# The front of RWKV tile 0 between the attention's units, in a two-layer trunk of attention, pooling, RWKV and experts

## The chip, the cores and the metric

The kernel runs on one core of a Trainium2 chip. The metric is the device time of one execution in microseconds. Three runs of the kernel before took 2276.37, 2271.18 and 2276.42 us; the median is 2276.37 us.

## What is computed

Two layers of a trunk on 256 latent and 256 context tokens of width 1024, in float32. Each layer mixes tokens in three ways side by side (multi-head latent attention, windowed pooling, RWKV-7 in both directions), multiplies the concatenation by `w_out` and then runs a mixture of 64 experts. The change touches the attention, the pooling, and what RWKV prepares for each token tile ahead of its scan.

```python
def mla_attend(q_nope, q_pe, k_nope, k_pe, v):
    s = jnp.einsum('bqhd,bkhd->bhqk', q_nope, k_nope) + jnp.einsum('bqhr,bkr->bhqk', q_pe, k_pe)
    pr = jax.nn.softmax(s.astype(jnp.float32) * MLA_SCALE, axis=-1).astype(v.dtype)
    return jnp.einsum('bhqk,bkhd->bqhd', pr, v)

def rwkv_prepare(z, p):
    B, L, _ = z.shape
    z = token_shift(z, p['rwkv_mu'])
    r, k, v, w_f, w_b, a_f, a_b, g_in = _split(z, RWKV_SPLITS)
    g = jax.nn.sigmoid(g_in) @ p['rwkv_g2']
    ...
    for d, (w_lo, a_lo) in enumerate(((w_f, a_f), (w_b, a_b))):
        log_w = -jax.nn.softplus(-(p['rwkv_w0'][d] + jnp.tanh(w_lo) @ p['rwkv_w2'][d])) - 0.5
        decay = jnp.exp(-jnp.exp(log_w.astype(jnp.float32)))
        a = jax.nn.sigmoid(p['rwkv_a0'][d] + a_lo @ p['rwkv_a2'][d])
        k_d = k * (1 + (a - 1) * p['rwkv_k_a'])
```

Latents attend to all 512 tokens, the context to its own 256. In layer 1, the last, only the two latent tiles are queries.

## The kernel before

The tokens lie in four tiles of 128 (two of latents, two of context). All five engines have programs written by hand, in order, tied by semaphores; a `Seen` counter gives each wait its number. There is no scheduler: the order of the source is the order on the engine. `end_phase` (its drain is L184) drains an engine, counts it in and waits until all five have come; `arrive` drains and counts in without a wait.

**Attention.** A unit is one head of one query tile: 32 in layer 0 (16 with 512 keys, 16 with 256), 16 in layer 1. For each unit PE turns the probabilities (four or two transposes, L979), issues the score of the unit after next (`score`, L958), and multiplies the turned probabilities of the unit before with the values (`attend`, L969). DVE copies the turned probabilities out of PSUM (`copy_probs`, L1938) and takes the row maximum of the unit after next and negates it (`maximum`, L1928 and L1929); after each tile it scales the output by the sums (`scale_out`, L1944 and L1945). ACT takes the exponential with its row sum (L1532). Scores stand in three PSUM banks in turn (`SCORE_BANK`, 0, 1 and 6), turned probabilities in banks 2 and 3, outputs in 4 and 5. All engines then meet in `end_phase`; SP has a load of five rows of `w_out` behind it (L708).

**Pooling** (`pooled`, from L994): for each of four channel groups, and for each pair of tiles, a product with the window matrix (L1006) into bank 0 or 1, a copy by ACT (`differences`, L1542), a product with the group's weights (L1000); DVE scales the result (`pool_out`, L1965). Layer 0 has eight groups, layer 1 four.

**The front of an RWKV tile** (`front`, PE from L1019, DVE from L1976, ACT in `low_rank` to `arrays_turned`) makes the arrays of one tile: PE shift products (L1026), DVE `zs` (L1983 to L1985), ACT low-rank tanh (L1554 to L1558), PE transposes (L1031, L1033), ACT copies (L1564, L1566), PE low-rank products (L1038), DVE bias sum (L1999), ACT tanh (L1572), DVE (L2003 to L2014, with a root by POOL, L2372), PE cumulative sums and gate (L1043 to L1048), ACT exponentials (L1579 to L1588), DVE products (L2017 to L2023), PE transposes in two halves (L1059), ACT copies into `arrT` and `RQT` (L1594, L1597). It uses banks 6 and 7. For tiles 1 to 3 its steps are given between the steps of the tile before. For tile 0 it runs behind the attention, its steps given alternately with the pooling groups. Behind it the matrices of tile 0 start (L1120 to L1126), which DVE masks (L2047 to L2056).

Later in the layer ACT makes a table `iota_e` (L1665) and squares of the output product (L1659).

## Time and profile before

| | |
|---|---|
| median of three runs | 2276.37 us (2271.18 to 2276.42) |
| span of the profiled execution | 2278.5 us; the profile gives no other time of it |
| PE busy | 1911.9 us, 84% |
| PE weight loads busy | 1113.7 us, 49% |
| DVE, ACT, POOL busy | 766.6 (34%), 359.6 (16%), 404.8 us (18%) |
| attention, layer 0 and layer 1 | 254.9 to 315.3 us, 1392.7 to 1435.4 us |
| attention's end to first RWKV matrices | 31.3 us, 31.4 us |

Busy times are shares of the whole span, over stages with different limits: the experts' stage takes most of it and moves most of the 570 MB. For a change in the attention and behind it one reads the stretches of those stages: which engine is full in them, and what ended each wait. DVE is VectorE, ACT ScalarE, POOL GpSimd, SP the engine that issues the loads. A PE row of the timeline merges matrix products of one line; its length runs until the last result is out, so rows overlap, and the distance of two starts tells what PE was held for. A float32 product has two records, a transpose one. PEclk is the granted clock as a share of 2.4 GHz.

### The profile page before, as it was taken

How to read it: one execution, taken by the hardware profiler on the slowest of the kernel's cores; microseconds unless marked ns; L12 is line 12 of the kernel's file. 1: busy time of each engine (PE TensorE's matmuls, PEld its weight loads, DVE VectorE, ACT ScalarE, POOL GpSimd, SP SyncE). 2: the span in 40 equal slices, each digit the busy share in tenths (PEclk: the TensorE clock that was granted, in tenths of full speed). 3: DMA queues.
4: the chain of work that ended last, by engine and by line, in shares of the span. 5: the costliest groups of instructions: out<-in, count | busy, mean ns of one | idle time of the engine just before them, and what ended most of it. 6: DMA issues, size and time to landing. Idle time of an engine off the chain costs nothing.

```text
span 2278.5 us, 41320 instructions
## 1 busy us (share of the span) xinstructions
PE 1911.9 (84%) x15973; PEld 1113.7 (49%) x15973; DVE 766.6 (34%) x1642; ACT 359.6 (16%) x796; POOL 404.8 (18%) x601
## 2 busy tenths in 40 slices
PE   5998898888989998989895889788879888888782
PEld 3444566664564444444442455566554444444441
DVE  4102366745561111111112823566471111111114
ACT  0002332321211111111110013232111111111110
POOL 0000001100022322232231000011012323233321
PEclk9999899998979999999997898899869999999996
DMA  9884010003069999999996720100348999999994
...
DMA packets 136381, 569.65 MB, mean 250 GB/s; under 512 B 24932, under 2 KB 35284, under 8 KB 102336
## 3 DMA queue, kind: packets, MB, share of 16 engines
...
## 4 chain that ended last, share of the span: by engine, by line
PE 47%; DMA 24%; SPq 11%; DVE 11%; issue 3%; ACT 3%; POOL 0%; POOLq 0%; DVEq 0%; ACTq 0%; PEldq 0%
DMA arena<-in_exp_w_up_dram 20%; PE pb L893 7%; SPq L733 7%; PE pb L1393 7%; PE pb L1396 4%; SPq L736 4%; PE pb L1073 3%; DMA arena<-in_ada_w_dram 2%; PE pb L1412 2%; PE pb L835 2%; PE pb L958 1%; PE pb L1149 1%; PE pb L924 1%; PE pb L1307 1%; PE pb L969 1%
## 5 line engine op out<-in xcount | busy, mean ns | idle before, releaser
L1396 PE MATMUL pb<-arena 128*64 128x256 f32 x3520 | 423.3, 393 | 89.9 <-DMA arena<-in_exp_w_up_dram 89.3
L1396 PEld LDWEIGHTS pb<-arena 128*64 128x64 f32 x3520 | 268.1, 139 | 219.3 <-issue 109.6
L2327 DVE TENSOR_TENSOR arena<-arena,pb 128x128 f32<-128x128 f32 (+1 forms) x128 | 39.5, 308 | 658.8 <-ACT arena L1733 658.8
L1412 PE MATMUL pb<-arena 128*64 128x512 f32 x880 | 213.1, 604 | 1.6 <-DVE arena L2333 1.6
L893 PE MATMUL pb<-arena 128*128 128x464 f32 (+3 forms) x480 | 185.9, 545 | 3.4 <-ACT arena L1479 3.4
L1393 PE MATMUL pb<-arena 128*128 128x512 f32 x288 | 151.4, 685 | 38.3 <-DMA arena<-in_exp_w_up_dram 35.2
L1733 ACT ACTIVATE arena<-pb 128x128 f32<-128x128 f32 (+1 forms) x128 | 37.7, 295 | 910.9 <-PE pb L1396 706.6
L2317 DVE COPY arena<-pb 128x512 f32<-128x512 f32 x110 | 76.2, 693 | 202.5 <-PE pb L1412 202.5
L893 PEld LDWEIGHTS pb<-arena 128*128 128x128 f32 x480 | 91.6, 194 | 90.9 <-issue 80.2
L2372 POOL TENSOR_TENSOR arena<-arena 128x1 f32<-128x1 f32 (+4 forms) x42 | 31.6, 752 | 579.7 <-DVE arena L1765 317.4
L2430 POOL DMA_INDIRECT arena<-h_rows,arena x110 | 115.1, 1046 | 93.8 <-POOL arena L2423 92.9
L2455 POOL DMA_INDIRECT y_rows<-arena x110 | 112.8, 1026 | 102.3 <-POOL arena L2448 95.4
L2448 POOL COPY arena<-arena 128x1 uint32 x128 | 23.2, 181 | 558.8 <-DVE arena L2317 436.8
L1393 PEld LDWEIGHTS pb<-arena 128*128 128x128 f32 x288 | 61.4, 219 | 116.9 <-issue 114.9
L1412 PEld LDWEIGHTS pb<-arena 128*64 128x64 f32 x880 | 53.5, 135 | 82.9 <-issue 82.6
L1073 PE MATMUL pb<-arena 128*128 128x512 f32 x192 | 90.1, 621 | 3.8 <-ACT arena L1616 2.3
L870 PE MATMUL pb<-arena 128*128 128x128 f32 x256 | 37.9, 296 | 56.9 <-DVE arena L1774 49.0
L2395 POOL TENSOR_TENSOR arena<-arena 128x512 f32<-128x512 f32 x32 | 40.3, 1279 | 221.3 <-DVE arena L2053 210.7
L1386 PE MATMUL pb<-arena 128*128 128x128 f32 x440 | 71.2, 284 | 0.0
L1721 ACT ACTIVATE arena<-pb 128x512 f32<-128x512 f32 x110 | 65.9, 599 | 26.0 <-PE pb L1386 25.8
L1386 PEld LDWEIGHTS pb<-arena 128*128 128x128 f32 x440 | 47.4, 140 | 45.0 <-issue 45.0
L835 PE MATMUL pb<-arena 128*32 128x256 f32 x768 | 50.5, 411 | 20.6 <-DMA arena<-in_ada_w_dram 20.6
...
## 6 DMA issues: line engine op xcount, KB each, us to landing
arena<-in_exp_w_gate_dram SPq DMA_DIRECT2D x128, 1024.0 KB, 13.5
arena<-in_exp_w_up_dram SPq DMA_DIRECT2D x128, 1024.0 KB, 25.2
arena<-in_exp_w_down_dram SPq DMA_DIRECT2D x128, 1024.0 KB, 25.0
...
arena<-in_w_in_dram SPq DMA_DIRECT2D x4, 1920.0 KB, 16.8
```

Of the source, the lines that this page charges most:

```text
L733: sp.dma_start(ring_gu[:, j, m], A[nm][l, bass.ds(e, 1)].rearrange("a (p k) n -> p (a k) n", p=P)).then_inc(S.w_gu_in[j], 16)
L736: sp.dma_start(ring_dn[:, j], A["exp_w_down"][l, bass.ds(e, 1)].rearrange("a (k p) n -> p (a k) n", p=P)).then_inc(S.w_dn_in[j], 16)
L835: last = mm(pb[32 * g:32 * g + 32, 2 + r % 2, 0:256], cs[:, k, :], w[:, k - ks[0], g * 256:(g + 1) * 256], start=(k == 0), stop=(k == KD - 1))
L893: last = mm(pb[:, 4 + n % 4, 0:wn], hT[:, k, i * P:(i + 1) * P], w_in[:, k, w0:w0 + wn], start=(k == 0), stop=(k == KD - 1))
L1073: last = mm(pb[:, Y_BANK[i % 2] + c, :], mixT[:, i % 2, k, :], w_out(k)[:, c * 512:(c + 1) * 512], start=(k == 0), stop=(k == KD - 1))
L1386: last = tr(pb[:, 0, k * P:(k + 1) * P], gx[:, j, k * P:(k + 1) * P], ident)
L1393: last = mm(pb[:, 2 + j % 2, :], gT[:, j % 2, k, :], ring_gu[:, j, :, k, :], start=(k == 0), stop=(k == KD - 1))
L1396: last = mm(pb[f * FEW:(f + 1) * FEW, 2 + j % 2, 0:FF], gT_few[:, j % 2, k, :], ring_gu[:, j, :, k, f * P:(f + 1) * P], start=(k == 0), st ...
L1412: last = mm(pb[c * FEW:(c + 1) * FEW, 5, :], aT_few[:, j % 2, k, :], w, start=(k == 0), stop=(k == 1))
L2317: last = V.tensor_copy(yx[:, j % 4, 0:512], pb[:, 5, :])
L2430: nc.gpsimd.indirect_dma_start(gx[:, j, 0:512], None, h_dram.rearrange("n (a d) -> (n a) d", a=2), bass.IndirectOffsetOnAxis(ap=idx_now[:, ...
L2455: nc.gpsimd.indirect_dma_start(y_dram.rearrange("n (a d) -> (n a) d", a=2), bass.IndirectOffsetOnAxis(ap=sl, axis=0), yx[:, j, 0:512], Non ...
```

## The change

- The front of tile 0 is no longer run behind the attention. Its first step on PE (shift products) comes right behind the first two scores; its other steps are given between units, after the units that the tables `FRONT_PE`, `FRONT_ACT` and `FRONT_DVE` name, one step each. The parameters are waited for inside the front of tile 0. DVE's last part is cut into three steps for tile 0.
- Scores take turns in two banks, 0 and 1, since the front uses bank 6.
- The turned probabilities of odd units are copied by ACT, one unit later in its program, right behind the next unit's exponential; DVE copies even units only. `probsT_ready` becomes two semaphores.
- Behind the attention PE, ACT, DVE and POOL `arrive` instead of `end_phase`; SP still waits for all. Pooling then runs alone.
- The copies of tile 0 into `RQT` are made from `arrT` behind the pooling. POOL's first root of a tile 0 moves ahead of the `arrive`.
- `probs`, `mrow`, `rsum`, `rinv`, `tmp`, `st` and `arrT` lie elsewhere in SBUF, so that the front writes nothing that the attention still reads.
- ACT's `iota_e` comes two or three steps later. In the second pass over crowded experts, a branch that this data does not take, two semaphores become one.

```diff
-        SCORE_BANK = (0, 1, 6)
+        SCORE_BANK = (0, 1)
...
+        FRONT_PE = {3: 1, 4: 1, 8: 1, 13: 1, 15: 1}
+        FRONT_ACT = {3: 1, 5: 1, 7: 1, 10: 1, 12: 1, 15: 1, 17: 1}
+        FRONT_DVE = {0: 1, 1: 1, 5: 1, 7: 1, 8: 1, 10: 1, 12: 1}
...
+                def attend(u):
+
+                    i, h = units[u]
+                    a, b = keys(i)
+                    pe.wait_ge(probsT_ready[u % 2], copied[u % 2] + u // 2 + 1)
...
+                score(0)
+                score(1)
+                ahead = front(0)
+                next(ahead)
+                for u, (i, h) in enumerate(units):
...
+                    if u >= 1:
+                        attend(u - 1)
+                    if u in FRONT_PE:
+                        next(ahead)
+                attend(len(units) - 1)
...
+                pe.wait_ge(att_ready, seen(att_ready, 2))
+                arrive(pe, "pe")
...
-                ahead = front(0)
-                pooling = pooled()
-                for stage in range(5):
-                    next(ahead)
-                    if stage < 4:
-                        for _ in range(2):
-                            next(pooling, None)
-                for _ in pooling:
+                for _ in pooled():
                     pass
...
+                ahead = first_front()
+                for u, (i, h) in enumerate(units):
...
+                    ac(probs[:, u % 2, 0:nk], pb[:, SCORE_BANK[u % 2], 0:nk], ACT.Exp, bias=mrow[:, u % 2:u % 2 + 1], scale=MLA_SCALE,
+                       accum_out=rsum[:, i, h:h + 1]).then_inc(probs_ready, 1)
+                    if u % 2 == 0 and u > 0:
+                        copy_probs(u - 1)
+                    if u in FRONT_ACT:
+                        next(ahead, None)
+                copy_probs(len(units) - 1)
...
-                ac(iota_e, c_("iota")[:, 0:FEW].rearrange("p (s a) -> p s a", a=1).broadcast_to([P, FEW, E]), ACT.Copy)
...
+                    else:
+                        ac(iota_e, c_("iota")[:, 0:FEW].rearrange("p (s a) -> p s a", a=1).broadcast_to([P, FEW, E]), ACT.Copy)
...
+                for u, (i, h) in enumerate(units):
+                    if u % 2 == 0:
+                        copy_probs(u)
+                    if u + 2 < len(units):
+                        maximum(u + 2)
+                    if h == 2 and i >= 1:
+                        scale_out(i - 1)
+                    if u in FRONT_DVE:
+                        next(ahead, None)
```

Three places show how the tables order the work. First PE in the attention. Before, one unit follows another:

```order
L979 MATMUL pb<-arena 128x128 x4
L958 MATMUL pb<-arena 128x512
L969 MATMUL pb<-arena 128x64 x4
L979 MATMUL pb<-arena 128x128 x4
L958 MATMUL pb<-arena 128x512
```

Now, in units 3 and 4 (L1035 turns, L1012 is the score, L1023 the values):

```order
L1035 MATMUL pb<-arena 128x128 x4
L1012 MATMUL pb<-arena 128x512
L1023 MATMUL pb<-arena 128x64 x4
L971 MATMUL pb<-arena 128x128
L973 MATMUL pb<-arena 64x128
L1035 MATMUL pb<-arena 128x128 x4
L1012 MATMUL pb<-arena 128x512
L1023 MATMUL pb<-arena 128x64 x4
L980 MATMUL pb<-arena 128x512 x2
```

The low-rank transposes stand at the end of unit 3 and the low-rank products at the end of unit 4.

Second VectorE in the attention, with the semaphores that each row waits for. Before, each unit is a copy and a maximum:

```order
L1938 COPY arena<-pb 128x512 [waits att_sum,probsT_sum,max_ready]
L1928 TENSOR_REDUCE arena<-pb 128x1 [waits probs_ready,score_sum,probsT_ready]
L1929 TENSOR_SCALAR arena<-arena 128x1 [waits dve_step]
L1938 COPY arena<-pb 128x512 [waits att_sum,probsT_sum,max_ready]
L1928 TENSOR_REDUCE arena<-pb 128x1 [waits probs_ready,score_sum,probsT_ready]
```

Now, in units 7 and 8 (L2034 is the copy, L2024 the maximum):

```order
L2024 TENSOR_REDUCE arena<-pb 128x1 [waits probs_ready,score_sum,max_ready]
L2025 TENSOR_SCALAR arena<-arena 128x1 [waits dve_step]
L1986 TENSOR_SCALAR arena<-arena 128x512 [waits r_th_ready,max_ready]
L1988 TENSOR_SCALAR arena<-arena 128x512 [waits r_lw_ready]
L1989 TENSOR_TENSOR arena<-arena 128x512 [waits dve_step]
L2034 COPY arena<-pb 128x512 [waits att_sum,probsT_sum]
L2024 TENSOR_REDUCE arena<-pb 128x1 [waits probs_ready,score_sum,probsT_ready0]
L2025 TENSOR_SCALAR arena<-arena 128x1 [waits dve_step]
L1991 SCALAR_TENSOR_TENSOR arena<-arena 128x512 [waits max_ready]
L1992 SCALAR_TENSOR_TENSOR arena<-arena 128x512 [waits dve_step]
L1994 TENSOR_TENSOR arena<-arena 128x256 [waits dve_step]
```

The odd unit 7 has no copy; the front's products stand behind the maxima of both, and a wait for ScalarE's tanh (`r_th_ready`) ahead of unit 8's copy.

Third PE behind the attention's last value products. Before, front and pooling take turns:

```order
L1026 MATMUL pb<-arena 128x480 x4
L1006 MATMUL pb<-arena 64x256 x4
L1000 MATMUL pb<-arena 128x64 x2
L1031 MATMUL pb<-arena 128x128
L1033 MATMUL pb<-arena 64x128
L1006 MATMUL pb<-arena 64x256 x2
L1000 MATMUL pb<-arena 128x64 x2
L1006 MATMUL pb<-arena 64x256 x2
L1000 MATMUL pb<-arena 128x64 x2
L1038 MATMUL pb<-arena 128x512 x2
```

Now pooling alone, up to the first matrices (L1065 is the window product, L1059 the weights, L1126 to L1132 the matrices):

```order
L1065 MATMUL pb<-arena 64x256 x2
L1059 MATMUL pb<-arena 128x64 x4
L1126 MATMUL pb<-arena 64x64
L1128 MATMUL pb<-arena 64x64
L1132 MATMUL pb<-arena 64x128
```

No row of the front is left there.

## Rows read from the trace of the kernel before

**Rows 1.** Stretches: length, busy time of each engine, PEclk, DMA share, GB/s
```profile
263.50:290.40 26.90, 26.90 (x181) 21.13 (x180) 20.20 (x40) 9.38 (x25) 0.00 (x0) 1.00 0.00 1
290.40:315.30 24.90, 22.14 (x159) 19.84 (x156) 20.14 (x56) 9.76 (x34) 0.00 (x0) 1.00 0.00 1
315.30:346.50 31.20, 27.15 (x108) 15.61 (x108) 14.88 (x28) 8.32 (x24) 1.01 (x1) 0.86 0.23 85
1392.50:1406.90 14.40, 14.10 (x38) 8.29 (x39) 6.15 (x12) 4.50 (x10) 0.00 (x0) 0.53 0.00 1
1406.90:1435.40 28.50, 27.46 (x189) 21.89 (x187) 20.26 (x40) 9.34 (x24) 0.00 (x0) 1.00 0.00 1
1435.40:1466.80 31.40, 20.84 (x76) 12.88 (x76) 14.22 (x26) 7.19 (x20) 1.01 (x1) 0.74 0.23 85
```

**Rows 2.** Timeline, PE, one unit: start, us, what [idle before <-releaser]
```profile
270.75 0.60 PE L979 MATMUL pb<-arena 128*128 128x128 f32 x4
271.19 1.02 PE L958 MATMUL pb<-arena 96*128 96x512 f32 x2
272.05 1.00 PE L969 MATMUL pb<-arena 128*128 128x64 f32 x8
272.89 0.60 PE L979 MATMUL pb<-arena 128*128 128x128 f32 x4
```

**Rows 3.** Timeline of DVE, the same unit
```profile
271.44 0.69 DVE L1938 COPY arena<-pb 128x512 f32<-128x512 f32 x1 [0.40 <-PE pb L979]
272.30 0.69 DVE L1928 TENSOR_REDUCE arena<-pb 128x1 f32<-128x512 f32 x1 [0.17 <-PE pb L958]
```

**Rows 4.** Timelines, DVE and PE: last scaling and first matrices, both layers
```profile
314.56 0.69 DVE L1945 TENSOR_TENSOR arena<-pb,arena 128x512 f32<-128x512 f32 x1
346.51 0.37 PE L1120 MATMUL pb<-arena 64*64 64x64 f32 x1
1434.70 0.69 DVE L1945 TENSOR_TENSOR arena<-pb,arena 128x512 f32<-128x512 f32 x1
1466.81 0.37 PE L1120 MATMUL pb<-arena 64*64 64x64 f32 x1
```

**Rows 5.** Timelines, PE and DVE: pooling groups, last wait, scaling (layer 0)
```profile
331.15 1.08 PE L1006 MATMUL pb<-arena 128*64 128x256 f32 x4
332.74 1.08 PE L1006 MATMUL pb<-arena 128*64 128x256 f32 x4
340.55 1.10 PE L1000 MATMUL pb<-arena 64*128 64x64 f32 x8 [0.65 <-ACT arena L1542]
342.00 1.42 DVE L1965 TENSOR_TENSOR arena<-pb,arena 128x256 f32<-128x256 f32 x4
```

**Rows 6.** Timeline, PE: shift products, decay sums, what follows (layer 0)
```profile
315.55 3.46 PE L1026 MATMUL pb<-arena 128*128 128x480 f32 x8 [1.34 <-PEq L184]
334.55 1.13 PE L1043 MATMUL pb<-arena 128*128 128x256 f32 x4
337.22 1.08 PE L1006 MATMUL pb<-arena 128*64 128x256 f32 x4
```

**Rows 7.** Front's stretch, busy times; timeline, DVE, ends of its longest step
```profile
319.10:342.00 22.90, 20.73 (x84) 11.67 (x83) 13.47 (x25) 6.89 (x20) 1.01 (x1) 0.85 0.21 83
335.21 0.69 DVE L2008 SCALAR_TENSOR_TENSOR arena<-arena 128x512 f32<-128x512 f32 x1
338.04 0.43 DVE L2014 TENSOR_TENSOR arena<-arena 128x256 f32<-128x256 f32 x1
```

**Rows 8.** Timeline, ACT: a copy of 512 columns from PSUM (layer 0)
```profile
343.15 0.60 ACT L1594 ACTIVATE arena<-pb 128x512 f32<-128x512 f32 x1 [2.39 <-PE pb L1059]
```

**Rows 9.** Timeline, ACT: the iota_e copy, a square behind it (layer 0)
```profile
523.20 3.61 ACT L1665 ACTIVATE arena<-arena 128x4096 bf16<-128x4096 f32 x1
575.37 1.02 ACT L1659 ACTIVATE arena<-pb 128x1024 f32<-128x1024 f32 x1 [3.52 <-PE pb L1073]
```

**Rows 10.** Timeline, PE: scores at the lower clock (layer 1)
```profile
1404.19 1.91 PE L958 MATMUL pb<-arena 96*128 96x512 f32 x2
```

303 lines of the change are left out of this document (154 added, 149 removed).

## The prediction

> **What bounds the kernel here.** I read the busy time by stretch first [rows 1]. It shows, for each of the two layers, the attention (layer 0 up to 315.3 us, layer 1 from 1392.5 to 1435.4) and the stretch behind it, in which pooling and the front of RWKV tile 0 run together until the first matrices (315.3 to 346.5 and 1435.4 to 1466.8). In the attention over 512 keys PE is busy for all of 26.90 us in layer 0 and 27.46 of 28.50 in layer 1; VectorE has 20 us and ScalarE 9 in the same time. In the stretch behind it no engine is full: in layer 1 PE is busy 20.84 of 31.40 us, VectorE 14.22, ScalarE 7.19. That stretch is a chain through four engines.
>
> Then one unit of the attention, on PE and on VectorE. On PE four transposes, a score product and four value products start at 270.75, 271.19 and 272.05, and the next unit's at 272.89 [rows 2]: 0.44 + 0.86 + 0.84 = 2.14 us, with no gap. VectorE copies (0.69), takes the maximum (0.69) and has waited 0.40 and 0.17 us for PE ahead of each [rows 3]. So PE sets the pace, VectorE has 0.57 us to spare in each unit of 2.14, and whatever is added on PE makes the attention longer.
>
> **The stretch that shrinks.** From the end of the attention's last scaling (314.56 + 0.69 = 315.25; 1434.70 + 0.69 = 1435.39) to the first matrix product (346.51; 1466.81) it takes 31.3 and 31.4 us now [rows 4]. Behind the change only pooling stands there. One pooling group takes PE 332.74 - 331.15 = 1.59 us; the last weights product waited 0.65 us for ScalarE's copy; the output scaling of VectorE is 1.42 us for four tiles, of which two wait for the last product [rows 5]. Layer 0 has eight groups: 8 x 1.59 = 12.7, and 0.65, 0.71 and about 0.4 of hand-over (an estimate, from the VectorE waits of 0.40 and 0.17 in rows 3) make 14.5. Layer 1 has four: 6.4 + 1.8 = 8.2. Gain: 31.3 - 14.5 = 16.8 and 31.4 - 8.2 = 23.2, together **40.0 us**. The barrier between attention and front, which now only SP's w_out load waits at, is in these numbers; that load is not wanted before the loop's last tile.
>
> **What PE gets in the attention.** Per layer: the shift products, 3.46 in their row, of which I count 3.4 since rows of one kind overlap; the sums of decays and the gate, 337.22 - 334.55 = 2.7 [rows 6]; two low-rank products of 512 columns, each 0.86 like a score, 1.7; 18 transposes at 0.44 for four, 2.0 [rows 2]. That is 9.8, with the small ones 10.0 us, and for two layers **20.0 us** of work on the engine that sets the pace. The shift comes while the granted clock is still low (0.53 in layer 1's first 14.4 us, the 1.2 GHz level [rows 1]). That costs nothing of its own if the clock rises at the same moment as before: the shift then only pushes other work behind that moment.
>
> **What the other engines get.** VectorE gives half of its copies away (0.69 each) and takes the front: 13.47 us busy in 25 instructions [rows 7]. Two units have 4.28 us of PE. VectorE's own work in them was 2 x 2.14 x 20.20 / 26.90 = 3.2 [rows 1]; less one copy that is 2.5. Each of the seven front steps stands ahead of a maximum, behind which the exponential, PE's transposes and so the next score wait. The longest step is six instructions from 335.21 to 338.47, 3.26 us [rows 7]: 2.5 + 3.3 - 4.3 = 1.5 us too much, and PE has scores of two units in hand to hide a part. Four steps are over 2 us; I take a stop of about 0.8 us on PE for each, 3 us per layer, **6 us** in all. The trace of before has no such stop: below, 0 (PE's own added work gives VectorE 10 us more), above, 10 per layer, seven stops of 1.4. I take 3, nearer to the lower end, since VectorE's 0.57 spare per unit over 16 units, 9.1, and half the copies, 8 x 0.69 = 5.5, together are 14.6 against 13.47 of new work.
>
> ScalarE is busy 9.38 of 26.90 us [rows 1], some 0.75 per unit; a copy of 512 columns takes it 0.60 [rows 8] against VectorE's 0.69. It runs beside PE's transposes and score (1.30) and is hidden; without that cover the 24 moved copies, 16 in layer 0 and 8 in layer 1, would cost up to 14 us. The Trainium skill ("ScalarE: Activation LUTs", Rules for kernel authors) speaks against this part: simple operations belong on VectorE, up to about three times faster in bf16. These are fp32 copies from PSUM, and the row shows ScalarE the faster. By the rule at its full factor a copy would be 2.1 us by estimate, beyond the cover by 0.8, and the 24 would take up to 19 us off the gain; the trace does not agree, and I put nothing.
>
> Edits with one answer: two score banks for three cost nothing, since PE issues a score only behind the transposes that waited for the exponential of the unit that used the bank. The pool scaling, the root on POOL and the parameter loads, issued when the latents are normalised, stay off the path. The four RQT copies run on ScalarE while PE waits for VectorE's scaling. The `iota_e` copy, 3.61 us, moves into the 3.52 us in which ScalarE idles before the squares [rows 9]: 0.1 us per layer, **0.2**. The merged semaphore is in a branch that does not run here.
>
> **The clock behind it.** Now the first matrix products run low, since PE idled before them: mean clock 0.74 in layer 1's stretch, 0.86 in layer 0's [rows 1]. Behind the change PE is busy through pooling, so I expect full clock and VectorE's first masks 1 us earlier per layer: **-2 us** (ends: 0 and -3).
>
> **Sum.** -40.0 + 20.0 + 6 + 0.2 - 2 = -16 us. The profiled span is 2278.5 us, 2.1 above the median of the runs, 2276.4; the page gives no time of its own for that execution, so the difference is laid on the median: **2260.5 us**. About 0.3%, 7 us, is what a measurement of this kernel can tell from no change.
>
> **Rivals.** (1) PE never stops: no 6, and the short waits left in layer 0's second half (PE busy 22.14 of 24.90 [rows 1]) close by 2, with -3 for the clock. -40 + 20 - 2 - 3 = -25: 2251. For it: VectorE's room of 14.6 against 13.5. Against: the steps are not spread as the room is.
>
> (2) The stops are at the upper end, 10 per layer: -40 + 20 + 20 - 2 = -2: 2274, no change. It needs every one of the seven steps to stop PE by 1.4 us.
>
> (3) **Slower:** the front does not overlap at all. All engines run in order, and each hand-over of the front (VectorE to POOL to VectorE, PE to VectorE to ScalarE to VectorE to PE) holds the softmax queued behind it. Then each layer's attention grows by the whole chain, about 28 us of the 31.4 [rows 4], in place of 13: -40 - 2 + 56 = +14: 2290. It decides where the attention grows by more than 21 us per layer. Against it: the tables put one to four units between one engine's step and the next one's, 2.1 to 8.6 us, where the hand-overs take 1 to 2.
>
> (4) The stops keep the clock low. Layer 1 shows what the lower level costs: a score of 512 columns has 1.91 us in its row at 1404.19 [rows 10] and 1.02 at the upper one [rows 2]. Eight more such microseconds per layer would cost 4 each: -16 + 8 = -8: 2268. The Trainium skill ("TensorE: Matmul & The Clock Gate", A second HAM failure mode: psum-queue depth-cycling) says that short idles between groups of products, while PSUM banks are cycled, can make the clock swing; here two banks take turns with new waits between. In the trace the attention's hand-overs at full pace keep 1.00 [rows 1], so it does not yet agree.
>
> **Chances.** Forecast 0.58 (-9 to -22), (1) 0.14, (2) 0.12, (3) 0.08, (4) 0.08. Faster by over 0.3%: 0.58 + 0.14 + 0.08 = 0.80; within 0.3%: 0.12; slower: 0.08. The range leaves out (2) and (3), 0.20, and reaches from just below (1) to the forecast's end with 4 per layer more of stops: 2249 to 2272.
>
> **What would show it.** First product of the RWKV matrices 14 to 15 us behind the attention's last scaling in layer 0 and about 8 in layer 1; the attention longer by 12 to 14 us in each; PE's waits in it mostly on the exponential at the units that carry a front step, none over 2 us; granted clock 1.00 from the attention's first rise to the matrices; `iota_e` never the releaser of the squares. Wrong would be: an attention over 20 us longer, a pooling stretch that waits for ScalarE's copies in each group, or a front that is still unfinished when pooling ends.

## The result, and the profile behind the change

| | before | changed |
|---|---|---|
| median | 2273.77 us (2270.08 to 2276.42, four executions) | 2250.15 us (2245.42 to 2256.34, four executions) |
| ratio | | 0.9891, 95% interval 0.9869 to 0.9912 |
| the two compared again, later | 2275.02 us | 2254.59 us, ratio 0.9910, interval 0.9890 to 0.9929 |
| span of the first profiled execution | 2278.5 us | 2248.9 us |

Faster by 20 to 25 us, 0.9 to 1.1%. The forecast was 16 us, 2260.5. The sign held and the range was just reached, but a gain of one and a half times the forecast wants a reason. The page's busy times of the changed kernel:

```profile
PE 1895.8 (84%) x15973; PEld 1107.1 (49%) x15973; DVE 751.9 (33%) x1618; ACT 370.1 (16%) x820; POOL 406.2 (18%) x601
```

Less PE time (1911.9 before), although the number of products is the same: the mean granted clock of the profiled execution is 0.929 where it was 0.922. By stretch, with the columns of [rows 1]: the attention from its first score to pooling, and pooling from its first product to the first RWKV matrices, of layer 0 and then of layer 1.

```profile
255.77:327.50 71.73, 67.03 (x396) 51.05 (x396) 48.52 (x112) 35.14 (x97) 1.01 (x1) 0.95 0.00 1
327.50:342.65 15.15, 14.27 (x65) 8.60 (x65) 1.51 (x4) 3.83 (x12) 0.00 (x0) 0.89 0.48 174
1383.03:1431.84 48.81, 45.06 (x269) 32.82 (x269) 34.05 (x68) 23.89 (x57) 1.01 (x1) 1.00 0.00 1
1431.84:1438.93 7.09, 6.24 (x32) 4.00 (x33) 0.76 (x2) 2.31 (x8) 0.00 (x0) 1.00 0.80 300
```

The stretch behind the attention has shrunk from 31 us [rows 1] to 15.15 and 7.09, and the clock in it is higher (0.89 and 1.00 for 0.86 and 0.74), though not full in layer 0. Layer 1's attention was at clock 0.53 for its first 14.4 us in [rows 1]; here its whole 48.81 us are at 1.00. PE's products ahead of that attention are the same as before.

The ends of the stretch, to hold against [rows 4]: the last scaling of each layer on DVE,

```profile
326.72 0.69 DVE L2041 TENSOR_TENSOR arena<-pb,arena 128x512 f32<-128x512 f32 x1
...
1431.03 0.69 DVE L2041 TENSOR_TENSOR arena<-pb,arena 128x512 f32<-128x512 f32 x1
```

and on PE, in the same order, the first pooling product and the first matrix product of each layer:

```profile
327.53 3.59 PE L1065 MATMUL pb<-arena 128*64 128x256 f32 x8 [1.15 <-DVE arena L2041]
...
342.65 0.27 PE L1126 MATMUL pb<-arena 64*64 64x64 f32 x1 [0.85 <-DVE arena L2066]
...
1431.84 1.94 PE L1065 MATMUL pb<-arena 128*64 128x256 f32 x8 [1.15 <-DVE arena L2041]
...
1438.93 0.27 PE L1126 MATMUL pb<-arena 64*64 64x64 f32 x1 [0.85 <-DVE arena L2066]
```

From the end of the last scaling (326.72 + 0.69 = 327.41; 1431.03 + 0.69 = 1431.72) to the matrices it is 342.65 - 327.41 = 15.24 us and 1438.93 - 1431.72 = 7.21 us, where [rows 4] had 31.3 and 31.4. PE waits 1.15 us for the scaling ahead of pooling, and 0.85 us for the pooled output ahead of the matrices.

PE's stops in the 512-key units of layer 0, from its timeline:

```profile
270.87 0.66 PE L1035 MATMUL pb<-arena 128*128 128x128 f32 x4 [0.93 <-ACT arena L1619]
...
273.97 0.66 PE L1035 MATMUL pb<-arena 128*128 128x128 f32 x4 [0.39 <-ACT arena L1619]
...
284.80 0.66 PE L1035 MATMUL pb<-arena 128*128 128x128 f32 x4 [0.29 <-ACT arena L1619]
...
299.31 0.66 PE L1035 MATMUL pb<-arena 128*128 128x128 f32 x4 [1.00 <-ACT arena L1619]
```

0.93 + 0.39 + 0.29 + 1.00 = 2.61 us, each for an exponential (L1619); the same four are in layer 1 (0.92, 0.40, 0.28, 1.00). The longest, on DVE's timeline:

```profile
294.43 0.69 DVE L2041 TENSOR_TENSOR arena<-pb,arena 128x512 f32<-128x512 f32 x1
295.16 0.69 DVE L2002 TENSOR_TENSOR arena<-pb,arena 128x512 f32<-128x512 f32 x1
...
297.57 0.68 DVE L2024 TENSOR_REDUCE arena<-pb 128x1 f32<-128x512 f32 x1
```

The scaling of the finished tile (0.69) and the front's products (295.16 to 297.57) stand in one unit, ahead of the maximum at 297.57; its exponential and PE's transposes at 299.31 wait for it.

Two of the forecast's small items. The `iota_e` copy on ACT (first row) ends just as the square (second row) could start:

```profile
565.82 3.62 ACT L1705 ACTIVATE arena<-arena 128x4096 bf16<-128x4096 f32 x1
569.45 1.03 ACT L1691 ACTIVATE arena<-pb 128x1024 f32<-128x1024 f32 x1
```

The copy ends at 569.44 and the square starts at 569.45, 3.63 us behind the start of the copy; in [rows 9] there were 3.52 us of idle time in this place. So the copy held the square up by 0.1 us at most, as put. And DVE's first mask in layer 1, 1.37 us behind the first matrix product:

```profile
1440.30 0.43 DVE L2089 TENSOR_TENSOR arena<-pb,arena 128x256 f32<-128x256 f32 x1 [1.42 <-PE pb L1132]
```

Before, that distance was 2.25 us (mask at 1469.06, matrices at 1466.81); in layer 0 it went from 2.10 to 1.36.

### The profile page after: what moved, and what is told of

Read it like the earlier page. It is cut to its first block, busy times and chain, and to the rows that moved or that the text cites. A ratio compares the mean times of both kernels' runs of the same rounds, so it can differ in the third digit from the quotient of the medians.

```text
span 2248.9 us, 41320 instructions
## 1 busy us (share of the span) xinstructions
PE 1895.8 (84%) x15973; PEld 1107.1 (49%) x15973; DVE 751.9 (33%) x1618; ACT 370.1 (16%) x820; POOL 406.2 (18%) x601
## 4 chain that ended last, share of the span: by engine, by line
PE 47%; DMA 24%; SPq 11%; DVE 11%; issue 3%; ACT 3%; POOL 0%; POOLq 0%; DVEq 0%; ACTq 0%; PEldq 0%
DMA arena<-in_exp_w_up_dram 21%; PE pb L899 7%; PE pb L1399 7%; SPq L739 6%; PE pb L1402 5%; SPq L742 4%; PE pb L1085 3%; DMA arena<-in_ada_w_dram 2%; PE pb L1418 2%; PE pb L841 2%; PE pb L1155 1%; PE pb L930 1%; PE pb L1012 1%; PE pb L1313 1%; PE pb L933 1%
## 5 line engine op out<-in xcount | busy, mean ns | idle before, releaser
L1402 PE MATMUL pb<-arena 128*64 128x256 f32 x3520 | 433.1, 399 | 83.6 <-DMA arena<-in_exp_w_up_dram 83.1
L1402 PEld LDWEIGHTS pb<-arena 128*64 128x64 f32 x3520 | 273.3, 142 | 217.6 <-issue 111.6
L2369 DVE TENSOR_TENSOR arena<-arena,pb 128x128 f32<-128x128 f32 (+1 forms) x128 | 39.5, 309 | 658.1 <-ACT arena L1766 658.1
L1399 PE MATMUL pb<-arena 128*128 128x512 f32 x288 | 148.5, 674 | 36.1 <-DMA arena<-in_exp_w_up_dram 32.9
L2489 POOL COPY arena<-arena 128x1 uint32 x128 | 23.4, 183 | 555.6 <-DVE arena L2359 432.8
L1418 PEld LDWEIGHTS pb<-arena 128*64 128x64 f32 x880 | 53.5, 135 | 82.9 <-issue 81.7
L1085 PE MATMUL pb<-arena 128*128 128x512 f32 x192 | 88.1, 610 | 3.9 <-ACT arena L1656 2.4
## 6 DMA issues: line engine op xcount, KB each, us to landing
arena<-in_exp_w_gate_dram SPq DMA_DIRECT2D x128, 1024.0 KB, 13.7
arena<-in_w_in_dram SPq DMA_DIRECT2D x4, 1920.0 KB, 16.8
```

What stands on the lines that cost most here:

```text
L1085: last = mm(pb[:, Y_BANK[i % 2] + c, :], mixT[:, i % 2, k, :], w_out(k)[:, c * 512:(c + 1) * 512], start=(k == 0), stop=(k == KD - 1))
L1399: last = mm(pb[:, 2 + j % 2, :], gT[:, j % 2, k, :], ring_gu[:, j, :, k, :], start=(k == 0), stop=(k == KD - 1))
L1402: last = mm(pb[f * FEW:(f + 1) * FEW, 2 + j % 2, 0:FF], gT_few[:, j % 2, k, :], ring_gu[:, j, :, k, f * P:(f + 1) * P], start=(k == 0), st ...
L1418: last = mm(pb[c * FEW:(c + 1) * FEW, 5, :], aT_few[:, j % 2, k, :], w, start=(k == 0), stop=(k == 1))
```

## Experiments

Two measures are read in every trace. The **stretch** of a layer is from the start of its first score product to the start of its first RWKV matrix. And the granted clock in the 16 us from the first score: a mean of 0.79 there says that 2 x (1 - 0.79) x 16 = 6.7 us of it were at the 1.2 GHz level. Where the fall came ahead of the first score, as in layer 0 of most traces (up to 8.7 us ahead), this counts only what is left of the low stretch; in the two traces of the kernel with the copies on VectorE layer 0's 16 us also take in the start of a later fall. This is the table of all traces; what each kernel is stands below.

| kernel | ratio to before | layer 0: stretch, clock | layer 1: stretch, clock |
|---|---|---|---|
| before | 1 | 91.57, 0.75 | 74.15, 0.57 |
| before_again | 0.9995 | 89.63, 0.73 | 71.81, 0.69 |
| copies_alone | 0.9992 | 90.67, 0.78 | 71.52, 0.70 |
| before_dummy | 1.0009 | 92.56, 0.84 | 70.43, 1.00 |
| changed | 0.9891 | 86.88, 0.79 | 55.90, 1.00 |
| after_again | 0.9910 | 86.70, 0.79 | 59.29, 0.79 |
| after_third | one execution | 86.78, 0.79 | 59.12, 0.80 |
| shift_late | 0.9968 | 96.14, 0.74 | 68.57, 0.69 |
| dve_copies | 0.9981 | 93.63, 0.82 | 61.78, 0.79 |
| dve_copies_2 | one execution | 101.78, 0.82 | 61.68, 0.79 |
| retimed | 0.9883 | 92.36, 0.85 | 57.52, 0.79 |
| late_wait | 0.9906 | 83.94, 0.80 | 58.18, 0.79 |
| shift_in_gaps | 0.9883 | 84.35, 0.79 | 53.49, 1.00 |
| three_steps | 0.9853 | 77.54, 1.00 | 51.62, 1.00 |

### The same two kernels again

The first question was whether the clock of layer 1 is the change's doing at all. No edit in either kernel.

> The kernel before, unchanged, once more. In its first trace the granted clock fell to the 1.2 GHz level at the very start of layer 1's attention (1392.7 us) and stayed there for 13.7 us; in the trace of the changed kernel it did not. Theory CHANCE: the fall hits whichever execution has an idle moment of PE at the wrong time, whatever the kernel. Then this trace can show the score products of layer 1's start at 1.0 us each (two in 1.02) and its attention 6 to 7 us shorter than in the first trace (67 to 68 us from first score to first matrices in place of 74.15), and executions of this kernel differ by up to 7 us. Theory CAUSED: the front in the attention keeps the clock up, by what stands in the program. Then the fall is here again, 13 to 14 us long, at the first score, and the stretch is 74 us. Both expect a ratio of 1.000 within 0.003.

> The changed kernel, unchanged, once more. Theory CHANCE: this trace can show the fall at layer 1's first score too, and its stretch from first score to first matrices is then 62 to 63 us in place of 55.90. Theory CAUSED: no fall there, 55 to 57 us. Both expect a ratio to the kernel before of 0.987 to 0.992, and layer 0's stretch at 86.9 us within 0.5.

Measured: 0.9995 (0.9979 to 1.0010) and 0.9910 (0.9890 to 0.9929). The 16 us behind the first score, layer 0 and then layer 1, columns as in [rows 1]. The first trace of the kernel before:

```profile
254.94:270.94 16.00, 15.86 (x68) 10.04 (x69) 9.28 (x19) 5.92 (x13) 0.00 (x0) 0.75 0.00 0
1392.66:1408.66 16.00, 15.86 (x48) 9.56 (x49) 7.13 (x15) 5.14 (x11) 0.00 (x0) 0.57 0.00 1
```

The second one:

```profile
258.01:274.01 16.00, 15.85 (x65) 9.84 (x66) 8.98 (x18) 5.92 (x13) 0.00 (x0) 0.73 0.00 0
1389.90:1405.90 16.00, 15.85 (x59) 9.63 (x60) 8.50 (x17) 5.92 (x13) 0.00 (x0) 0.69 0.00 1
```

The first trace of the changed kernel:

```profile
255.77:271.77 16.00, 15.07 (x51) 8.42 (x52) 8.09 (x17) 5.54 (x14) 0.10 (x1) 0.79 0.00 0
1383.03:1399.03 16.00, 14.68 (x68) 9.06 (x69) 10.63 (x22) 7.57 (x21) 1.01 (x1) 1.00 0.01 2
```

The second one:

```profile
254.70:270.70 16.00, 15.07 (x52) 8.36 (x52) 8.21 (x17) 5.54 (x14) 0.22 (x1) 0.79 0.00 0
1384.22:1400.22 16.00, 15.07 (x51) 8.41 (x52) 8.09 (x17) 5.54 (x14) 0.10 (x1) 0.79 0.00 1
```

Low for 8.0 and 13.8 us, then 8.6 and 9.9, in the kernel before; for 6.7 and 0, then 6.7 and 6.7, in the changed one. Layer 1's stretch moves with it: 74.15 and 71.81 before, 55.90 and 59.29 changed. Both theories are half right: 71.81 and 59.29 lie between what either of them gave. The fall at the first score is no property of the kernel before: the changed kernel has it too in its second trace, and the first trace flattered it by 3.4 us. But it is shorter in the changed kernel, 6.7 us or less against 9.9 or more in layer 1. A third trace, later, showed 6.7 and 6.4:

> The changed kernel a third time, for a trace. RISE and CHANCE together: layer 1's lower clock lasts 0 to 7 us from the first score and its stretch to the first matrices is 55.9 to 59.4 us; layer 0's is 86.5 to 87 us where the clock falls for 3.4 us at the start of pooling, and up to 8 us more where it stays low through pooling.

Measured: 2250.47 us in its one execution; stretches 86.78 and 59.12, within what was expected.

### The copies and the two banks without the front

```diff
-        SCORE_BANK = (0, 1, 6)
+        SCORE_BANK = (0, 1)
...
-                for u, (i, h) in enumerate(units):
-                    copy_probs(u)
+                for u, (i, h) in enumerate(units):
+                    if u % 2 == 0:
+                        copy_probs(u)
...
+                    if u % 2 == 0 and u > 0:
+                        copy_probs(u - 1)
+                copy_probs(len(units) - 1)
```

(the first loop is DVE's, the last lines ACT's; the semaphores follow, and the front stays behind the attention)

> The kernel before with two score banks, the odd probability copies on ScalarE and the one semaphore merged, but the front left behind the attention, beside pooling. My sum has these parts at nothing: 2274 us, ratio 0.999 to 1.001, PE's attention over 512 keys busy all of its time as before, attention of layer 0 within 0.5 us of 60. Rival BANKS: two banks leave PE no score in hand, and a stop of 0.1 to 0.3 us per unit shows: 48 units by 0.2, 10 us, ratio 1.004. Rival ROOM: what is freed on VectorE shortens the units over 256 keys in layer 0's second half, where PE waits: 1 to 3 us, ratio 0.999. That a large part of the gain of 24 us comes from the copies would show as a ratio below 0.997.

Measured: 0.9992 (0.9980 to 1.0003). BANKS falls; PE has no stop over 0.25 us in the 512-key units. A trace of ROOM is there: in layer 0's second half the waits are 0.35 us where they were 0.59, twice, the third is 0.19 where it was 0.33, and a fourth of 0.18 is gone; 0.8 us that no measurement can tell. Layer 0's attention took 58.9 us, 1.1 below the 60 and so outside what was expected. These parts alone are worth nothing, as forecast.

### The front without the copies

```diff
-                    if u % 2 == 0 and u > 0:
-                        copy_probs(u - 1)
...
-                copy_probs(len(units) - 1)
...
-                    if u % 2 == 0:
-                        copy_probs(u)
+                    copy_probs(u)
```

(the first two are ACT's, the last DVE's; the odd units' semaphore follows)

> The changed kernel with every probability copy on VectorE again: the front is given between the units, but no copy goes to ScalarE. Theory ROOM (the prediction's): the copies make room for the front on VectorE, so without them 16 and 8 copies of 0.69 us come back in layers 0 and 1; VectorE's own 0.57 us of spare per unit over the units that carry the front is 9.1 us against 13.5 of front, and PE stops 3 to 6 us longer per layer: 2256 to 2262 us, ratio 0.992 to 0.995. Rival FREE: VectorE had the room anyway, the front spreads over it, ratio within 0.001 of the changed kernel's 0.989. Rival QUEUE: ScalarE's copy behind the next exponential was itself late, and the time falls below the changed kernel's, ratio under 0.988.

Measured: 0.9981 (0.9965 to 0.9996), 2269.8 us. Worse than any theory had it: without the copies on ACT about four fifths of the gain are gone. The longest waits of PE in layer 0's 512-key units, at places where the changed kernel has none:

```profile
270.59 1.10 PE L1023 MATMUL pb<-arena 128*128 128x64 f32 x8 [0.76 <-DVE arena L2031]
...
272.32 1.11 PE L1035 MATMUL pb<-arena 128*128 128x128 f32 x4 [0.62 <-ACT arena L1619]
...
303.49 1.10 PE L1023 MATMUL pb<-arena 128*128 128x64 f32 x8 [1.27 <-DVE arena L2031]
...
305.21 0.66 PE L1035 MATMUL pb<-arena 128*128 128x128 f32 x4 [0.62 <-ACT arena L1619]
```

and the stretches around them, columns as in [rows 1]:

```profile
270.50:282.00 11.50, 10.79 (x44) 7.82 (x45) 6.86 (x16) 4.24 (x14) 1.01 (x1) 0.70 0.00 0
303.40:315.00 11.60, 10.89 (x58) 9.77 (x59) 6.89 (x15) 3.99 (x10) 0.00 (x0) 0.71 0.01 1
```

PE idles 6.1 us in layer 0's attention in place of 3.5 and 4.4 in place of 2.6 in layer 1: 2.6 and 1.8 us more, below the 3 to 6 per layer that ROOM had. But at 270.5 and at 303.4, behind the stops of 0.76 with 0.62 and of 1.27 with 0.62, the clock falls to 0.70 and 0.71 for the stretch: 2 x 0.30 x 11.5 = 6.9 us at the lower level, and 6.7 at the second place. A layer that is at half speed for 13.6 us does 6.8 us less work. This is the forecast's rival (4), in a kernel that gives VectorE more to do. A second trace was to say whether it is chance:

> The changed kernel with every probability copy on VectorE, once more, for a second trace. In its first one PE stood still for 6.1 us in layer 0's attention and 4.4 in layer 1's (3.6 and 2.6 with the copies on ScalarE), and the granted clock fell twice inside layer 0's attention, 6.8 us each, behind stops of 0.76 with 0.62 and of 1.27 with 0.62 us. Theory STOPS: these stops make the clock fall, so it falls again at one of these two units at least in either layer, and layer 0's stretch is again 90 to 94 us. Rival CHANCE: the falls are elsewhere or absent, and the stretch is 87 to 89 us, only the longer stops above the changed kernel's 86.8.

```profile
270.50:282.00 11.50, 10.13 (x41) 7.38 (x42) 7.51 (x16) 4.13 (x14) 1.01 (x1) 0.70 0.00 0
303.40:316.00 12.60, 11.06 (x87) 10.23 (x88) 9.61 (x22) 6.09 (x16) 0.00 (x0) 1.00 0.01 1
```

The fall at the first of the two places is there again, to the same 0.70; at the second the clock stays at 1.00 this time. Layer 1 has the same stops (0.77 with 0.62, 1.27 with 0.62) and no fall behind them in either trace. So STOPS, which wanted a fall in either layer, fails as it was put: the same stops were followed by a fall in three places of eight. The stretch of layer 0 was 101.78 us, beyond the 90 to 94 expected, since the clock fell a second time ahead of pooling and stayed low through it (24.06 us of pooling, at 0.50); this execution took 2278.26 us. That a lower clock in and behind the attention accounts for all that the measured ratio lost (16 to 20 us against the changed kernel) is not shown; in the two layers' stretches of the first trace the loss is 93.63 - 86.79 + 61.78 - 58.10 = 10.5 us against the changed kernel's mean.

### Where the steps stand

```diff
-        FRONT_PE = {3: 1, 4: 1, 8: 1, 13: 1, 15: 1}
-        FRONT_ACT = {3: 1, 5: 1, 7: 1, 10: 1, 12: 1, 15: 1, 17: 1}
-        FRONT_DVE = {0: 1, 1: 1, 5: 1, 7: 1, 8: 1, 10: 1, 12: 1}
+        FRONT_PE = {2: 1, 4: 1, 8: 1, 13: 1, 15: 1}
+        FRONT_ACT = {2: 1, 4: 1, 7: 1, 10: 1, 12: 1, 15: 1, 17: 1}
+        FRONT_DVE = {0: 1, 3: 1, 4: 1, 7: 1, 8: 1, 11: 1, 12: 1}
```

> The changed kernel with other numbers in the three tables: VectorE's steps at units 0, 3, 4, 7, 8, 11, 12, PE's at 2, 4, 8, 13, 15, ScalarE's at 2, 4, 7, 10, 12, 15, 17. In the two traces of the changed kernel PE stands still in the 512-key units for 0.93, 0.40, 0.28 and 1.00 us, 2.6 us per layer, each time for an exponential behind a VectorE step. Theory STEPS: the stops come from where the steps stand, and with no two steps in neighbouring units at the start and none beside the scaling of the finished tile, they shrink to under 1 us per layer: 2 us per layer, 4 us in all, ratio 0.988 where the changed kernel has 0.990. Rival LOAD: VectorE is full and the stops only move to other units: same sum of 2.6 us per layer, ratio 0.990. On the clock: if short stops are what lets it fall, no fall inside either attention here.

What is left of PE's stops in layer 0's 512-key units:

```profile
268.97 0.66 PE L1035 MATMUL pb<-arena 128*128 128x128 f32 x4 [0.42 <-ACT arena L1619]
...
297.77 1.09 PE L1001 MATMUL pb<-arena 128*128 128x128 f32 x8 [0.36 <-DVE arena L2010]
```

0.42 + 0.36 in place of 2.61, and the same two in layer 1 (0.42, 0.36): STEPS holds, LOAD falls. The time is 0.9883 (0.9867 to 0.9899), as expected, though the interval takes in the changed kernel's ratio as well. No fall inside either attention behind the one at its start. The profiled execution had a long one behind it, in pooling (from PE's first pooling product to the matrices):

```profile
323.85:347.25 23.40, 22.55 (x65) 13.15 (x65) 1.51 (x4) 3.83 (x12) 0.00 (x0) 0.52 0.30 112
```

Clock 0.52 and 23.40 us, where the changed kernel has 15.15. That is where the 92.36 in the table comes from, and it was this execution alone that took 2262.69 us; the kernel's three others took 2246.56 to 2253.03. Whether the tables have a part in it, one trace can't tell. The attention itself, from first score to pooling, went from 71.7 to 69.0 us, of which 1 us is a shorter low stretch at its start (4.8 us for 6.7).

### Pooling without the wait ahead of it

```diff
-                pe.wait_ge(att_ready, seen(att_ready, 2))
+                scaled = seen(att_ready, 2)
...
                         pe.wait_ge(diff_ready, seen(diff_ready))
+                        if u == PG:
+                            pe.wait_ge(att_ready, scaled)
```

> The changed kernel with one edit: PE's wait for the attention's last scaling stands at the fifth pooling group of layer 0 (in layer 1 nowhere) instead of ahead of pooling. The wait is 1.15 us in each layer of every trace of the changed kernel, and directly behind it the clock fell in each trace of layer 0, for 3.4 us in two and for 27 and 31 us in two others (the retimed kernel and one with the copies on VectorE), where pooling took 23.4 and 24.1 us in place of 15.1. Theory IDLE: without the wait the fall goes. 2.3 us for the waits and 1.6 and more for the clock, ratio 0.988, and executions that lie closer together than the 11 us of the changed kernel. Rival COVER: the first pooling product waits as long for something else, ratio 0.990.

Pooling of layer 0, from its first product to the matrices:

```profile
324.68:338.15 13.47, 12.62 (x64) 7.94 (x64) 2.41 (x6) 3.82 (x12) 0.00 (x0) 1.00 0.53 195
```

13.47 us at 1.00, where it was 15.15 at 0.89: the wait and the fall behind it are gone, and the stretches are 83.94 and 58.18 us, 2.8 and 1.1 below the changed kernel's second trace at the same clock. So far IDLE, and COVER falls. In the time it can't be seen: 0.9906 (0.9887 to 0.9926), not told from the changed kernel's 0.990, with the 0.988 expected just outside the interval. The executions lie within 6.2 us (2249.86 to 2256.01); the changed kernel's lay within 10.9 and, in the second comparison, 5.8.

### The shift in PE's idle time

In `front`, for tile 0: `mm(pb[:, (4 if i == 0 else 6) + c, 0:part], ...)`, with a `yield` behind the first half; VectorE's step at unit 0 goes out of `FRONT_DVE`, PE's `front(0)` and its first step from behind the first scores, and

```diff
                     if i + 1 < NT:
                         project(i + 1)
+                    else:
+                        pe.wait_ge(qkv_raw, seen(qkv_raw))
+                        ahead = front(0)
+                        next(ahead)
...
+                next(ahead)
                 pe.wait_ge(qkT_ready, seen(qkT_ready))
-                seen(qkv_raw)
...
                 maximum(0)
                 maximum(1)
                 ahead = front(0)
+                next(ahead)
```

> The changed kernel with tile 0's shift products given earlier: half ahead of PE's wait for the last rotated keys, half ahead of its wait for their copy, in banks 4 and 5; VectorE's first step ahead of its first probability copy. In the traces PE idles 1.43 and 1.12 us at these two waits in each layer, and the shift is 3.4 us of PE at the full clock. Theory GAPS: 2.5 us per layer go into idle time, 5 us in all, ratio 0.988. Theory CLOCK with it: the fall at the first score comes because PE idles ahead of it; with the gaps filled layer 1's attention starts at full clock, and its stretch from first score to first matrices is 52 to 53 us (55.9 less 3.4). Rival CHANCE: a fall of 7 to 14 us at the first score here too, as in the other kernels. Rival HELD: VectorE's step delays the first maxima's followers, and what is gained ahead of the scores is lost in the first three units: ratio 0.990.

PE in layer 0: the two halves, the first scores, and the transposes behind them.

```profile
251.56 1.77 PE L945 MATMUL pb<-arena 128*128 128x480 f32 x4
...
256.24 1.78 PE L945 MATMUL pb<-arena 128*128 128x480 f32 x4
...
257.85 1.88 PE L1018 MATMUL pb<-arena 96*128 96x512 f32 x4
...
260.73 0.66 PE L1039 MATMUL pb<-arena 128*128 128x128 f32 x4 [0.99 <-ACT arena L1623]
```

The scores follow the second half without a wait. GAPS and HELD both show: the 3.4 us are out of the attention, and in their place PE waits 0.99 us at 260.73 and then 0.47 and 0.62, while DVE does its first step. Layer 0's stretch is 2.4 us shorter than the changed kernel's. In layer 1 the clock is 1.00 from the first score on, as CLOCK had it, and the stretch is 53.49, half a us above its 52 to 53. In layer 0 there is no fall at the score either; the 0.79 in the table is one that came at 266, behind the three stops, which layer 1 has too and without a fall. Ratio 0.9883 (0.9865 to 0.9901), as GAPS had it; the interval takes in HELD's 0.990 as well.

### The three together

The edits of the last three kernels in one: the tables of the retimed kernel (without DVE's step at unit 0, which stands ahead of the units), the shift in the two waits, and the wait at the fifth pooling group.

> Both edits of the two kernels ahead of this together, and PE's wait for the last scaling moved from the attention's end to the first pooling product that writes the banks it reads (in layer 0 the fifth group; in layer 1 there is none). In the traces that wait is 1.15 us per layer. If the three add up: 4 + 5 + 2.3 = 11 us below the changed kernel, ratio 0.985. If STEPS, GAPS and the wait each hide one another (VectorE late at the start either way), 5 to 6 us: 0.9875. A stretch from first score to first matrices of 86.8 - 3.4 - 2 - 1.15 = 80.2 us in layer 0 and, at full clock, 49.4 in layer 1.

Ratio **0.9853** (0.9838 to 0.9868), 2243.5 us: the fastest kernel of this study, and below the changed kernel's two intervals. The three add up (0.985); the 0.9875 of steps that hide one another lies outside the interval. PE in layer 0:

```profile
257.92 0.66 PE L1039 MATMUL pb<-arena 128*128 128x128 f32 x4 [0.99 <-ACT arena L1625]
...
261.20 1.10 PE L1029 MATMUL pb<-arena 128*128 128x64 f32 x8 [0.47 <-DVE arena L2040]
...
262.93 0.66 PE L1039 MATMUL pb<-arena 128*128 128x128 f32 x4 [0.62 <-ACT arena L1625]
...
319.11 1.94 PE L1071 MATMUL pb<-arena 128*64 128x256 f32 x8
```

The three stops of the start are there (0.99, 0.47, 0.62); of the later ones in the 512-key units a wait of 0.36 us is left, and pooling starts at 319.11 without a wait. The clock is 1.00 behind both first scores:

```profile
255.05:271.05 16.00, 13.92 (x73) 8.97 (x72) 11.87 (x25) 7.58 (x22) 1.01 (x1) 1.00 0.00 0
1377.88:1393.88 16.00, 13.92 (x73) 8.97 (x72) 11.87 (x25) 7.58 (x22) 1.01 (x1) 1.00 0.01 2
```

The stretches are 77.54 and 51.62 us, 2.7 less than expected in layer 0 (it now starts at full clock) and 2.2 more in layer 1 (those three stops).

### What brings the clock back

The traces so far suggested that the shift's long products right behind the first scores end the lower clock sooner. Two kernels put that to the test from both sides: products of the shift's size without a front, and the front with the shift later.

```diff
                 score(0)
                 score(1)
+                for c in range(2):
+                    for k in range(2):
+                        mm(pb[:, 7, 0:480], shift[:, k, 0:P], zr[:, k, c * 480:(c + 1) * 480], start=True, stop=True)
```

> The kernel before, with four extra products of 480 columns (the shift's size and operands) into a bank that nothing reads, right behind the first two scores of each layer; nothing else moves. So far the lower clock lasted, counted from the first score, 8.1, 8.7 and 7.2 us in layer 0 and 13.7, 9.9 and 9.5 in layer 1 in the three traces without the front in the attention, and 6.9, 6.6, 3.8, 5.2, 4.8 and 0, 6.9, 6.9, 6.6, 6.8 in the five with the shift right behind the first scores. Theory RISE: the shift's long products bring the clock back sooner. Then here too it ends 4 to 7 us behind the first score in both layers; the products cost 3.4 us of PE at the full clock and 6.8 at the lower, and 1.5 to 3 us per layer come back: attention up by 2 to 4 us per layer, ratio 1.001 to 1.003. Rival PACE: the clock returns by the time since the fall whatever runs; then it ends 8 to 14 us behind the first score as in the kernel before, and the ratio is 1.003 to 1.005. Rival NEXT: it is the rest of the front that brings it back.

```profile
257.00:273.00 16.00, 16.00 (x65) 9.65 (x66) 7.93 (x17) 5.58 (x12) 0.00 (x0) 0.84 0.00 0
1394.42:1410.42 16.00, 15.99 (x80) 10.55 (x81) 9.78 (x20) 6.68 (x15) 0.00 (x0) 1.00 0.01 1
```

Low for 5.1 us from the first score in layer 0 and not at all in layer 1, where three traces without such products had 7.0 to 8.6 and 9.6 to 13.8. Layer 1 says nothing here: there was no fall, so nothing was brought back. In layer 0 the length has to be counted from the fall, which came 8.7 us ahead of the first score; the low stretch is 13.7 us long. In before_again the fall came 8.4 us ahead, and the low stretch is 17.1 us long. That is RISE; by PACE the two would be alike. The time agrees: 6.8 us of PE work were added at the full clock's price, and the ratio is 1.0009 (0.9993 to 1.0024), below the 1.003 to 1.005 of PACE, so that part of it came back. In layer 1 the attention with the extra products is even shorter, 42.73 us from the first score to the first pooling product where it was 46.39 and 44.58; those two contain 13.8 and 9.9 us at the lower clock, and less half of that they are 39.5 and 39.6. What answers NEXT stands with the next kernel.

```diff
-        FRONT_PE = {3: 1, 4: 1, 8: 1, 13: 1, 15: 1}
-        FRONT_ACT = {3: 1, 5: 1, 7: 1, 10: 1, 12: 1, 15: 1, 17: 1}
-        FRONT_DVE = {0: 1, 1: 1, 5: 1, 7: 1, 8: 1, 10: 1, 12: 1}
+        FRONT_PE = {1: 1, 4: 1, 5: 1, 8: 1, 13: 1, 15: 1}
+        FRONT_ACT = {4: 1, 5: 1, 7: 1, 10: 1, 12: 1, 15: 1, 17: 1}
+        FRONT_DVE = {2: 1, 3: 1, 6: 1, 7: 1, 8: 1, 10: 1, 12: 1}
...
                 ahead = front(0)
-                next(ahead)
```

> The changed kernel with the shift products given behind unit 1 instead of right behind the first two scores, and VectorE's first three, ScalarE's first and PE's third step a unit or two later to match; the rest of the tables stands. By RISE the first units run without the long products, and the lower clock ends later: 8 to 9 us behind the first score in layer 0 and 9 to 10 in layer 1, where the changed kernel has 7 or less in both; 1 to 1.5 us longer per layer, ratio 0.991. By PACE no difference in the clock: 7 us or less in both layers, ratio 0.990.

```profile
258.44:274.44 16.00, 15.85 (x52) 8.88 (x53) 6.24 (x14) 5.47 (x12) 0.00 (x0) 0.74 0.00 0
1396.97:1412.97 16.00, 15.86 (x48) 8.84 (x49) 5.54 (x12) 4.84 (x10) 0.00 (x0) 0.69 0.00 1
```

Low for 8.3 and 9.9 us, as RISE had it (8 to 9, 9 to 10), and as in the kernels without a front. The low stretch of layer 1 from the fall to the rise, in after_again and then in shift_late:

```profile
1384.31:1391.13 6.82, 6.82 (x9) 2.90 (x10) 1.69 (x4) 2.71 (x5) 0.00 (x0) 0.50 0.01 2
...
1396.72:1406.96 10.24, 9.85 (x21) 5.07 (x22) 3.82 (x8) 4.30 (x9) 0.00 (x0) 0.50 0.01 2
```

The same length in the traces in which the fall came at the same place; the long products are the shift's, or in before_dummy those of its size:

| fall | long products later or none | long products right behind the first scores |
|---|---|---|
| layer 0, 5.4 to 5.7 us ahead of the first score | before 13.7 | retimed 10.2 |
| layer 0, 6.4 to 6.5 us ahead | copies_alone 13.7 | dve_copies 10.2 |
| layer 0, 8.4 to 8.7 us ahead | before_again 17.1, shift_late 17.1 | before_dummy 13.7, dve_copies_2 13.7 |
| layer 1, within 0.7 us of it | before 13.7, before_again 10.2, copies_alone 10.2, shift_late 10.2 | after_again, after_third, dve_copies, dve_copies_2, retimed, late_wait: 6.8 each |

In each row the low stretch is 3.4 us shorter or more with the long products there. (The changed kernel's own traces and late_wait have their falls in layer 0 at places for which no trace of the other kind exists.) In the second column of layer 0 the clock is back 0.2 to 1.6 us after the first long product has begun, so not all four are needed; what about them does it, these runs do not tell. So RISE holds and PACE falls. NEXT falls too: in after_again the clock is back at 1391.13, while PE is at the shift's products (1387.74 to 1392.65) behind the two scores, and it has given nothing else of the front by then.

The ratio, 0.9968 (0.9948 to 0.9987), is 13 us worse than the 0.991 expected. The trace has what the expectation lacked. Three of DVE's steps now stand in neighbouring units (6, 7 and 8), and PE stops for 1.86 us in each layer. In layer 0 the clock stays up behind that stop; in layer 1 it does not:

```profile
1427.66 1.12 PE L1034 MATMUL pb<-arena 128*128 128x128 f32 x4 [1.86 <-ACT arena L1618]
1428.57 1.92 PE L1012 MATMUL pb<-arena 96*128 96x512 f32 x2
```

Right behind it the score takes 1.92 us, where [rows 2] had 1.02: the clock has fallen, and it stays low for 17 us. And in layer 0 the clock fell at the start of pooling, which took 23.46 us.

## Why the prediction was right in sign and short in size

**The stretch behind the attention (gain 40.0).** 31.3 and 31.4 became 15.24 and 7.21 us: 40.2. The forecast of 14.5 and 8.2 missed by +0.7 and -1.0. The +0.7 is two errors of opposite sign: the pooling term was 1 us too large in both layers, and in layer 0 the clock fell for 3.4 us at the start of pooling, which cost half of that and which the forecast did not have. The start value in layer 0 also varies: in before_again the stretch took 29.0 us (25.33 from the first pooling product, and 3.66 for the shift ahead of it), and over before, before_again and copies_alone it is 30.7 in the mean.

**PE's work and its stops (10.0 and 3 per layer).** The attention from first score to the end of the last scaling went from 60.31 (315.25 - 254.94) to 71.64 us in layer 0. Both contain time at the lower clock; less half of it, 8.0 / 2 and 6.7 / 2, they are 56.3 and 68.3: 12.0 more. In layer 1 it is 42.73 - 13.8 / 2 = 35.8 and 48.69, which had none: 12.9 more. The forecast was 13. Of it the stops are 2.6 us per layer, as put, and in layer 0 the short waits of the second half gave back 0.8. So these terms were right. Layer 0 as a whole met its forecast of -3.8 us by luck: the means of three traces (before, before_again, copies_alone; changed, after_again, after_third) are 90.62 and 86.79, but in them the attention grew by 11.6 us as it stands, not 13, and the stretch behind it gave 15.5, not 16.8.

**The step that failed** is the sentence on the shift: "That costs nothing of its own if the clock rises at the same moment as before." It does not rise at the same moment. In the same traces the lower clock behind the first score lasts 7.9 us in layer 0 and 11.1 in layer 1 without the shift (means of 8.0, 8.6, 7.0 and of 13.8, 9.9, 9.6), and 6.7 and 4.4 with it (0, 6.7, 6.4 in layer 1). That is 1.2 + 6.7 = 7.9 us less at half speed, some 4 us that the forecast put at 0. The 0 in layer 1 is a fall that did not come, and nothing says that this is the change's doing: one of seven traces with the shift behind the first scores has no fall in layer 1, and one of five without it (before_dummy) has none either. Without that trace it is some 3 us. before_dummy and shift_late show that the shift does it, and from both sides: with the fall at the same place the low stretch is 3.4 us shorter or more with the long products right behind the first scores than without them or with them later. Layer 1's stretch lost 72.49 - 58.10 = 14.4 us in the mean, where the forecast had 10.2: 3.3 of the difference are the clock at its start, 0.7 the stretch behind.

**The clock behind it (-2).** The masks come 0.7 and 0.9 us earlier: -1.6. Right for the masks; the full clock through pooling that it was drawn from came in layer 1 only (0.89 in layer 0).

**Sum.** -3.8 and -14.4 for the stretches and -1.6 for the masks are -19.8 us. The two comparisons measured -24.8 (-29.8 to -20.0) and -20.5 (-25.0 to -16.2), worked out from the ratios. What lies between is open. The spans of the same six traces differ by 25.4 us in the mean: 18.2 in the two stretches, and 7.2 in the rest of the execution (2.3 ahead of layer 0's first score, 3.0 between the layers' stretches, 1.9 behind), of which the masks are 1.6. Between layer 0's first matrices and layer 1's first score the kernels took 1039.9 to 1046.2 us, with and without the front, and the kernel before alone 1042.3 to 1046.2; no run here was made to tell that apart.

**The copies.** Right that they cost nothing: copies_alone, 0.9992. The prediction also called them part of VectorE's room, 5.5 us of 14.6, and there it was too mild: without them the loss was 0.8% and not a few microseconds. In the stretches of its first trace that loss is 10.5 us: the sum of PE's stops grew by 4.3 us, and of the rest most is the clock, since the two stretches have 17.5 and 7.1 us at the lower level where the changed kernel's traces have some 10 and 4.4 in the mean. The Trainium skill ("ScalarE: Activation LUTs", Rules for kernel authors) sends `relu`, `max`, `min`, `add` and `mul` to VectorE, and its row names no copy; carried over to copies it would have chosen the kernel with the copies there. This case's runs do not agree: 0.60 us for a copy on ScalarE [rows 8] against 0.69 on VectorE [rows 3], and 0.9891 for the kernel against 0.9981.

**The rivals.** Rival (1), PE never stops, had 2251, almost the time measured, and was still wrong: PE does stop, 2.6 us per layer. A number that fits does not show its mechanism. (2) falls by the same 2.6 where it wanted 10. (3) falls: the attention grew by 12 to 13 us, not 21. (4) did not happen in the changed kernel's attention, which has 1.00 from the first rise on in three traces; behind it, the wait of 1.15 us ahead of pooling was followed by a fall of 3.4 us in layer 0. It was a near miss: dve_copies and shift_late are two small edits away, and there the clock falls behind stops of 0.76 with 0.62 (two places of four), 1.27 with 0.62 (one of four), and 1.86 us (one of two). The Trainium skill ("TensorE: Matmul & The Clock Gate", A second HAM failure mode: psum-queue depth-cycling) warns of just that, short idles between groups of products; these traces agree where the clock fell, and the places where it did not, with the four stops of 0.28 to 1.00 us in the changed kernel, show that not every such idle does it.

**What would show it.** The matrices came 15.24 and 7.21 us behind the last scaling (14 to 15, about 8); PE waited for exponentials, none over 2 us; the attention grew by 12 to 13 us where the clock is taken out, but by 6.0 us in layer 1 as it stands in the two first traces (48.69 - 42.73). That gap of 7 us was the sign, and the forecast had no row for it. The clock was to be 1.00 from the first rise to the matrices, and in layer 0's pooling it was 0.89. `iota_e` cost the squares 0.1 us at most.
